# A level of the inverse: its first product waits for one VectorE copy, the products behind it for the other

### Which function is being tuned?

```python
kb = k * beta[..., None]
a_mat = jnp.where(strict, jnp.einsum('bhncd,bhnsd->bhncs', kb, k) * decay, 0.0)
a_mat = a_mat + jnp.eye(C, dtype=jnp.float32)
rhs = jnp.concatenate([v * beta[..., None], kb * jnp.exp(gc)[..., None]], axis=-1)
sol = lax.linalg.triangular_solve(a_mat, rhs, left_side=True, lower=True, unit_diagonal=True)
u, w = sol[..., :dv], sol[..., dv:]
def step(S, xs):          # scanned over the chunks of a head
    v_new = u_c - jnp.einsum('bhcd,bhde->bhce', w_c, S)
    o = jnp.einsum('bhcd,bhde->bhce', qd_c, S) + jnp.einsum('bhcs,bhse->bhce', aqk_c, v_new)
    S = S * gl_c[..., None, None] + jnp.einsum('bhcd,bhce->bhde', kd_c, v_new)
```

### What does the change do?

The step `pl` of levels 1 to 6 comes after `D` of the level before, no longer after `T`; the step `dd` of levels 1 to 6 comes after `T` of the level before as well as after `P`. Both are changed in two places: in the steps given to the planner, and in the semaphore waits of TensorE.

```diff
@@ -348,7 +348,7 @@
             for l in range(7):
-                after = [k("at"), k("u")] if l == 0 else [k(f"T{l - 1}")]
+                after = [k("at"), k("u")] if l == 0 else [k(f"D{l - 1}")]
                 yield st("pe", k(f"pl{l}"), 0.14, *after)
                 yield st("act", k(f"P{l}"), 0.39, k(f"pl{l}"))
@@ -356,11 +356,11 @@
                 elif l < 6:
-                    yield st("pe", k(f"dd{l}"), 0.27, k(f"P{l}"))
+                    yield st("pe", k(f"dd{l}"), 0.27, k(f"P{l}"), k(f"T{l - 1}"))
                     yield st("dve", k(f"D{l}"), 0.43, k(f"dd{l}"))
                     yield st("dve", k(f"T{l}"), 0.43, k(f"dd{l}"))
                 else:
-                    yield st("pe", k("dd6"), 0.14, k("P6"))
+                    yield st("pe", k("dd6"), 0.14, k("P6"), k("T5"))
                     yield st("act", k("T6"), 0.37, k("dd6"))
@@ -1397,7 +1397,7 @@
                             else:
-                                pe.wait_ge(V.sem, V.at(n, f"T{l - 1}"))
+                                pe.wait_ge(V.sem, V.at(n, f"D{l - 1}"))
@@ -1405,6 +1405,8 @@
                             pe.wait_ge(A.sem, A.at(n, f"P{l}"))
+                            if l:
+                                pe.wait_ge(V.sem, V.at(n, f"T{l - 1}"))
```

### Where does the old version spend its time?

How to read it: one execution, slowest core, us unless ns; L and a number is a source line. 1 busy time by engine, 2 the same in 40 slices (tenths; PEclk the granted TensorE clock), 3 DMA queues, 4 the chain that set the end, 5 groups by cost and what they waited for, 6 DMA issues and landing times. The chain is left out here.

```text
span 1388.9 us, 29001 instructions; the slowest of 8 cores (1376.9 to 1388.9 us)
## 1 busy us (share of the span) xinstructions
PE 1146.3 (83%) x9032; PEld 627.1 (45%) x9032; DVE 777.7 (56%) x1376; ACT 795.9 (57%) x1600; POOL 485.7 (35%) x766
## 2 busy tenths in 40 slices
PE   1457888888878978979988898899970899999996
PEld 1333354544444544545555545555550354444442
DVE  0273667847848668676685767968540112333334
ACT  1641767868868778777667566757640113333332
POOL 2323243433333434617355546645350110111110
PEclk9968999999989979989999899989775898999999
DMA  9944222022003103122404131222299811131114
GB/s 163 287 94 76 46 38 45 13 39 45 5 16 50 28 19 50 32 73 41 99 9 106 21 85 33 71 50 49 70 145 177 201 38 46 60 122 62 61 57 151
DMA packets 58915, 99.80 MB, mean 72 GB/s; under 512 B 12792, under 2 KB 38936, under 8 KB 55184
## 3 DMA queue, kind: packets, MB, share of 16 engines
q0 software_dynamic: 9456, 33.97, 16.5%
q1 hardware_dynamic: 49312, 63.98, 15.3%
HBM read 105.24 MB, written 27.11 MB: 95 GB/s over the span
## 5 line engine op out<-in xcount | busy, mean ns | idle before, releaser
L1294 PE MATMUL ps_B<-sb_hT,sb_wt 128*128 128x512 bf16 x1024 | 274.6, 399 | 16.1 <-PEq L525 6.1
L1356 PE MATMUL ps_B<-sb_hT,sb_arena 128*128 128x512 bf16 x1024 | 271.5, 391 | 14.8 <-ACT sb_arena L1530 5.8
L63 ACT ACT_TABLE_LOAD x162 | 207.8, 1283 | 79.9 <-PE ps_B L1857 33.6
L1650 DVE SCALAR_TENSOR_TENSOR sb_arena<-sb_arena,sb_vecs 128x1024 f32<-128x1024 f32 x144 | 204.8, 1423 | 29.9 <-POOL sb_arena L1109 26.5
L1857 PE MATMUL ps_B<-sb_hT,sb_arena 128*128 128x512 bf16 (+1 forms) x640 | 127.6, 343 | 36.3 <-PEq L1011 31.6
L1600 ACT ACTIVATE sb_arena<-ps_B 128x256 bf16<-128x256 f32 x224 | 87.5, 396 | 108.1 <-PE ps_B L1403 107.0
L1294 PEld LDWEIGHTS ps_B<-sb_hT,sb_wt 128*128 128x128 bf16 x1024 | 92.6, 101 | 111.7 <-issue 38.9
L1912 DVE TENSOR_TENSOR sb_arena<-ps_B,sb_arena 128x512 f32<-128x512 f32 (+1 forms) x66 | 44.8, 678 | 164.2 <-PE ps_B L1857 125.7
L1356 PEld LDWEIGHTS ps_B<-sb_hT,sb_arena 128*128 128x128 bf16 x1024 | 89.5, 99 | 97.3 <-issue 28.3
L1889 ACT ACTIVATE sb_arena<-ps_B 128x512 bf16<-128x512 f32 (+1 forms) x66 | 38.8, 588 | 129.7 <-PE ps_B L1857 129.6
L1708 DVE CAST_PREDICATED sb_arena<-sb_mkb,ps_B 128x256 bf16<-128x256 uint16 x160 | 69.0, 432 | 65.4 <-PE ps_B L1413 64.5
(11 more groups left out here) (278 smaller groups left out, 2270.0 us busy)
## 6 DMA issues: line engine op xcount, KB each, us to landing
sb_arena<-xp SPq DMA_DIRECT2D x8, 1024.0 KB, 21.7
sb_wt<-w_head POOLq DMA_DIRECT2D x8, 1024.0 KB, 11.4
sb_arena<-w_bra POOLq DMA_DIRECT2D x32, 256.0 KB, 5.6
S_s<-sb_arena SPq DMA_DIRECT2D x8, 1024.0 KB, 5.7
sb_arena<-xp SPq DMA_DIRECT2D x16, 512.0 KB, 4.2
y_p<-sb_arena SPq DMA_DIRECT2D x16, 512.0 KB, 2.9
sb_wt<-ada_w POOLq DMA_DIRECT2D x4, 1024.0 KB, 13.8
za_scratch<-sb_arena SPq DMA_DIRECT2D x32, 128.0 KB, 2.9
```

The costliest lines, as they stand in the source:

```text
L63: self.act.preload_act_table_set(self.SETS[name])
L1294: ins = pe.matmul(out=B[0][:, :], lhsT=wt[:, k, j * 128:(j + 1) * 128], rhs=hT[:, k, t0:t0 + 512], start=(k == 0), stop=(k == 7))
L1356: ins = pe.matmul(out=B[1][:, :], lhsT=wA[:, j, k, :], rhs=hT[:, k, t0:t0 + 512], start=(k == 0), stop=(k == 7))
L1650: d_c[j].up(dve.scalar_tensor_tensor(out=acc, in0=pres[j][:, t:t + HW], scalar=vecs[:, V_CB + t * 24 + ch:V_CB + t * 24 + ch + 1], in1=acc ...
```

### What were the times without the change?

| what | before |
|---|---|
| median of 3 runs | 1390.72 us (1389.24 to 1393.03) |
| the profiled execution | 1390.53 us |
| its span on the slowest core | 1388.9 us |
| TensorE (PE) busy | 1146.3 us, 83% of the span |
| VectorE (DVE) busy | 777.7 us, 56% |
| ScalarE (ACT) busy | 795.9 us, 57% |
| GpSimd (POOL) busy | 485.7 us, 35% |

### What was expected?

The prediction took TensorE, the fullest engine, to bound the head stage, where only idle time could shrink. Keeping 4 us of at most 13.2 us saved gave 1386.5 us, range 1376 to 1398.

### What happened to the run time?

Run time went up by 1.4%.

The change made the kernel slower: 1410.07 and 1411.81 us against 1389.24 to 1393.03 before, a ratio of 1.0144 with a 95% interval of 1.0122 to 1.0167, about 20 us. The profiled execution took 1410.07 us.

The account below looks back on a forecast made before the run.

Parts of the forecast that it names:

- The first product of a level: Head stage, line 1403: could start 0.33 us earlier, not waiting for the second VectorE copy; 40 stops, at most 13.2 us saved.
- the products behind it: Products reading the transpose, over 0.6 us after the second copy: the wait moved to them should be free.
- 4 us were to be kept: Head stage: of the 13.2 us at most saved, 4 us taken as kept, giving 1386.5 us.
- the freed 0.43 us: TensorE's queue: the planner uses the second copy's 0.43 us to put the product that much earlier, ahead of long projections.
- a shorter chain of levels: Head stage: the only gain if the real queue waits as long as before, on an engine full for 88%.
- The strongest way to a slower kernel: Rebuilt order: products just ahead of their data hold up projections; 40 more 0.3 us stops, half hidden, 1397 us; slower 0.24.
- full for 88% of the stage: TensorE in the head stage: idle 103.7 of 835 us; its work can't be removed by the change, only idle time can.

### Why was the prediction wrong?

The forecast was 1386.5 us, a little faster; the kernel takes 1410 to 1412. The main cause: the planner, which orders the queues of all engines when the program is built, ranks each step by the longest chain of steps behind it. The edit also shortens that chain, so that branch A, other work of the same stage, overtakes the work that feeds the inverse. The inverse starts at 194 instead of 166 us, and the head stage ends 31.5 us later, of which a shorter stop ahead of the tail gives 11.1 back. Giving those ranks to the kernel before, with its waits and its rule for placing steps in time untouched, made it 2.03% slower; giving the changed kernel its old ranks back took off 0.55, 1.70 and 1.18 per cent of the time before at three settings of the planner (its margin between engines, 0.35, 0.34 and 0.36 us). The loss of the change is 1.44%. The late start is one part of it: with only the first two of branch A's 16 units put back behind, 0.68 of the 1.70 per cent returned. How the rest divides over the stage stays open.

- The first product of a level was to save at most 13.2 us of waiting, the products behind it were to pay nothing for the wait moved to them, and 4 us were to be kept. The first two held: with the waits changed and every queue in its old order, TensorE shows no stop in front of those products for the copy that the wait moved to. But nothing was kept: in that run the time was 1.0002 of before; TensorE's stops at the first product fell from 21.8 to 11.1 us, and three other waits of its queue grew by 6.2 us. The Trainium skill, "PSUM — Partial Sum Buffer", section "Engine vs sequencer instructions", says that matmuls start and complete in program order. The trace fits this: a matmul that starts earlier only helps if the next in the queue has its data, and 6.2 of the 10.7 us reappear there.
- That the planner would use the freed 0.43 us to place a product earlier, with a shorter chain of levels as the gain: this is the step that failed. The forecast saw one use of the list of dependencies, the placement in time, and put the other at nothing. The list is read a second time, for the ranks, and there the same 0.43 us (with 0.3 for a handover) count in each of 6 levels and 16 groups, 70 us. It put the first projection, the start of the work that feeds the inverse, from 27.9 us above branch A to 24.6 us below. The function that does this stood in the source.
- The strongest way to a slower kernel was said to be products that stand just ahead of their data, at 1397 us. The side was right, the way was not: with the old ranks and products placed by the first copy, the time was 0.9980 and 0.9989 of before in two of three orders. The third, 1.0089, is the one at the kernel's own margin of 0.35 us; a control that only reorders the old kernel lost 0.64%, so this fits chance, and part of it came with a lower clock on some cores, but at that one setting it was not taken apart further.
- TensorE was called full for 88% of the stage, so that a chain would matter little, and only its idle time was thought to change. What fills it changed most. In the head stage its idle time grew from 126.0 to 131.5 us, while the same 7090 matmuls kept it busy for 827.6 us instead of 802.4, at a mean granted clock of 0.90 instead of 0.92. The clock is not the whole of it: at the planner's margin of 0.36 us it was 0.91 with the old ranks and with the new, and the new ranks still made the head stage 19.9 us longer, 10.9 of it busy and 9.0 idle. Why the same matmuls take longer in the new order stays open.

The range up to 1398 us also left too little room for a reordering of all queues: the new orders measured here, without the low ranks, lie between 0.9980 and 1.0089, and the change fell outside because the low ranks came on top.

### What carries over to other kernels?

When an edit goes into the input of a scheduler, read everything that the scheduler makes of it: a dependency that becomes shorter can lower the priority of all that stands ahead of it, and work that an overstated chain brought in early can come late with a correct one. Try the waits and the order apart: here the waits alone, in the old order, were worth nothing, and the order all of the loss. And judge an order by several draws, since one small change of a margin moved this kernel by 0.6%. Before two busy times are compared, see that both traces have all their records: 144 missing matmuls of 9032 made TensorE look emptier here than it was.

### What did the runs show of the hardware that was not expected?

Cores that run the same program in one execution can be granted different clocks, for a while. In the profiled execution of the changed kernel with its old queue ranks, core 0 and core 3 in two stretches of the head stage (start, end and length in us; busy time and instructions of TensorE's matmuls and weight loads, VectorE, ScalarE and GpSimd; mean granted clock of TensorE, share of the DMA engines, GB/s), core 0:

```profile
350.00:575.00 225.00, 193.43 (x1730) 106.33 (x1729) 158.79 (x289) 173.69 (x354) 85.40 (x140) 0.92 0.16 33
575.00:800.00 225.00, 199.42 (x1749) 117.02 (x1743) 152.45 (x260) 148.27 (x317) 110.37 (x192) 0.89 0.24 54
```

and core 3:

```profile
350.00:575.00 225.00, 193.38 (x1729) 106.12 (x1728) 159.30 (x291) 173.76 (x354) 85.95 (x141) 0.92 0.17 33
575.00:800.00 225.00, 206.81 (x1664) 118.54 (x1659) 140.62 (x245) 141.93 (x303) 97.89 (x179) 0.79 0.22 52
```

From 350 to 575 us both are alike; then core 3 has a mean of 0.79 and does 245 VectorE instructions where core 0 does 260. Core 2, on the same die, has 0.79 as well, and the other five have 0.89 like core 0. Core 0 ended after 1386.7 us, core 3 after 1404.3, and the kernel's time is that of the slowest.
